# Edits to waits, loads and roundings in a two-layer streaming encoder step on eight cores

## What was changed

The wait for the stored y (y_stored) stands behind the If/Else, and SyncE's other waits stand ahead of its store. The twelve pieces of the band bias are issued by ScalarE, one for each head, not by SyncE. The 1 MB memory input comes in one load in place of two halves, with one semaphore. The orders in which the output stage rounds weight tiles and memory tiles are new. TensorE begins with 9 multiplications of zeros on the prompt cores (6 before) and none on core 7 (3 before). On core 7 the suffix products of a head's high part and of its carry are taken ahead of the wait for the low part. The softmax of layer 1 is normalised right behind its scores on core 7, and on the prompt cores for the last unit, whose scores come one step later. The token norm's sums come behind the third block of values, not the second. The first product of layer 1 waits for h1 tile by tile. Lines of the diff that only drop blank lines are left out.

```diff
-            self.mem_again = (T_HEAD + 13, T_HEAD + 13)
+            self.mem_again = T_HEAD + 13
             self.when = {"s": [2, 3, 4, 5, 5, 6, 7, 8], "t": [4, 4, 5, 6, 7, 7, 8, 9], "v": [5, 6, 7, 7, 8, 9, 10, 10]}
...
             self.bias_at = ("in", 1)
-            self.mem_again = (T_OUT0 + 12, T_OUT0 + 14)
-            self.when = {"s": [2, 3, 5, 6], "t": [4, 5, 7, 8], "v": [5, 6, 8, 9]}
+            self.mem_again = T_OUT0 + 14
+            self.when = {"s": [2, 3, 5, 7], "t": [4, 5, 7, 8], "v": [5, 6, 8, 9]}
             self.groups = [(0, P, 0), (P, CHUNK, 0)]
...
         self.tok_before = (0, 2 * KT)
-        self.hi_behind = ((9,), (10,), (11,), (), (12, 13), (14, 15), (16, 17), (18, 19))
-        self.lo_behind = ((8,), (9,), (10,), (11,), (12, 13), (14, 15), (16, 17), (18,))
-        self.rest_behind = {4: (0, 1), 5: (2, 3), 6: (4, 5, 6, 7)}
-        self.warm = 3 if past else 6
+        self.hi_behind = ((9,), (10,), (11,), (12, 13), (14, 15), (16,), (17, 18), (19,))
+        self.lo_behind = ((8,), (9,), (10,), (11, 12), (13, 14), (15, 16), (17,), (18,))
+        self.rest_behind = {5: (0, 1, 2, 3), 6: (4, 5, 6, 7)}
+        self.warm = 0 if past else 9
         self.norms1 = (1, MH + 1) if past else (2, MH + 2)
...
     turns = {i + 1: (x + "t", g) for i, (x, g) in enumerate(OWN) if x != "out1"}
-    order, scored = [], []
+    order, scored, last = [], [], len(attention_units(sh)) - 1
     for i, x in enumerate(OWN[:-2]):
...
             order.append(turns[i])
-        order += [("n", u) for u in scored]
+        if not sh.past:
+            order += [("n", u) for u in scored if u != last]
         order += [(step, u) for step in ("v", "t") for u, at in enumerate(sh.when[step]) if at == i]
...
                 order.append(gates[1])
+            if sh.past or u == last:
+                order.append(("n", u))
         if not scored:
...
             both(eng, "sync")
+            eng.wait_ge(sems["y_stored"], 32)
...
 SEMAPHORES = (
-    ["consts_in", "tables_in", "gains_in", "masks_in", "bias_in", "x_in0", "x_in1", "x_in2", "x_in3", "res_in", "mem_in0", "mem_in1", "kc_in0", "kc_in1",
+    ["consts_in", "tables_in", "gains_in", "masks_in", "bias_in", "x_in0", "x_in1", "x_in2", "x_in3", "res_in", "mem_in", "kc_in0", "kc_in1",
        "vc_in0", "vc_in1", "pm_in", "wc_in"]
...
         sp.dma_start(gains[:, :, :, :], a["gains"].rearrange("p (c l k) -> p c l k", c=3, l=2)).then_inc(S("gains_in"), 16)
-        for half in range(2):
-            ks = slice(half * KT // 2, (half + 1) * KT // 2)
-            sp.dma_start(mt[:, ks, :], a["mem"][:, ks, :]).then_inc(S(f"mem_in{half}"), 16)
+        sp.dma_start(mt[:, :, :], a["mem"]).then_inc(S("mem_in"), 16)
         for w in range(4):
...
-        def load_mem_half(half):
-            ks = slice(half * KT // 2, (half + 1) * KT // 2)
-            sp.dma_start(mt[:, ks, :], a["mem"][:, ks, :]).then_inc(S(f"mem_in{half}"), 16)
...
                 projected(sp, use)
-            for half in range(2):
-                if w == sh.mem_again[half]:
-                    if not sh.past:
...
-                        sp.wait_ge(S("o_ready"), SBH)
-                    load_mem_half(half)
+            if w == sh.mem_again:
+                if not sh.past:
...
+                    sp.wait_ge(S("o_ready"), SBH)
+                sp.dma_start(mt[:, :, :], a["mem"]).then_inc(S("mem_in"), 16)
             if w == T_OUT0 + 2 * EARLY_OUT:
...
                 sp.dma_start(a["bias_rows"], bias_rows[0:SWH, :]).then_inc(S("bias_out"), 16)
-            t, rest = divmod(w - (T_HEAD + 8), 2)
-            if rest == 0 and 0 <= t < SWT:
...
-                sp.wait_ge(S("bias_out"), 16)
-                src = bass.AP(a["bias_rows"].tensor, 2 * t * REL + CHUNK - 1, [[REL, 2], [-1, CHUNK], [1, KEYS]])
-                sp.dma_start(a["bias_full"][:, t, :].rearrange("(h q) k -> h q k", h=2), src).then_inc(S("bias_full"), 16)
             if w == T_QM + RING and not sh.past:
...
-        store_out(sp, 1)
-        sp.wait_ge(S("y_stored"), 32)
         sp.wait_ge(S("k_stored0"), 16 * SBH // 2)
...
         sp.wait_ge(S("w_stored"), 48)
+        store_out(sp, 1)
...
                 values(("v", g, t), (h,) if sh.past else (h[:, :, 0, :], h[:, :, 1, :]), slice(t * P, (t + 1) * P), P, s)
-                if g == 0 and t == min(1, sh.vblocks - 1):
+                if g == 0 and t == min(2, sh.vblocks - 1):
                     norm_tokens()
...
-            pe.wait_ge(S("sp_lo_done"), hd + 1)
+            def carried(part):
+                for out, src, n in sh.carries:
+                    i = mm(flat[:, out:out + n], minus[:, :], part[:, src:src + n], False)
+                return i
...
+            if sh.past:
+                pe.wait_ge(S("sp_hi_done"), hd + 1)
+            else:
+                pe.wait_ge(S("sp_lo_done"), hd + 1)
             for part in (sp_hi, sp_lo):
+                if sh.past and part is sp_lo:
+                    pe.wait_ge(S("carry_hi_done"), hd + 1)
+                    carried(carry_hi)
+                    pe.wait_ge(S("sp_lo_done"), hd + 1)
                 for c0 in range(0, SB, 512):
...
             pe.wait_ge(S("carry_lo_done"), hd + 1)
-            for part in (carry_hi, carry_lo):
-                for out, src, n in sh.carries:
-                    i = mm(flat[:, out:out + n], minus[:, :], part[:, src:src + n], False)
-            i.then_inc(S("arg_ready"), 1)
+            if not sh.past:
+                carried(carry_hi)
+            carried(carry_lo).then_inc(S("arg_ready"), 1)
...
-        pe.wait_ge(S("h1_ready"), 1)
         for n, (t0, cnt, j, blk) in enumerate(sh.v1):
...
             for k in range(KT):
+                if n == 0:
+                    pe.wait_ge(S("h1_ready"), k + 1)
                 mm(out[0:cnt, 0:P], h1[:, k, t0:t0 + cnt], wt[:, 0, k, :], k == 0)
...
             for k in ks:
-                act.wait_ge(S(f"mem_in{2 * k // KT}"), 16 * (l + 1))
+                act.wait_ge(S("mem_in"), 16 * (l + 1))
                 A(mh_hi[:, k, :], mt[:, k, :], ACT.Copy, scale=gains[:, 2, l, k:k + 1]).then_inc(S("tok_hi"), 1)
...
             ks = slice(half * KT // 2, (half + 1) * KT // 2)
-            act.wait_ge(S(f"mem_in{half}"), 16)
+            act.wait_ge(S("mem_in"), 16)
             squares(mem_sq[:, ks, :], mt[:, ks, :])
...
+        def bias_piece(t):
...
+            src = bass.AP(a["bias_rows"].tensor, 2 * t * REL + CHUNK - 1, [[REL, 2], [-1, CHUNK], [1, KEYS]])
+            act.dma_start(a["bias_full"][:, t, :].rearrange("(h q) k -> h q k", h=2), src).then_inc(S("bias_full"), 16)
...
             A(sig[:, :], z_sb[:, :], ACT.Exp, scale=-1.0).then_inc(S("sig_exp"), 1)
+            bias_piece(hd)
         split_hi(T_OUT0 + RING)
...
             squares(y_sq[:, m, :], yT[:, m, :])
+            if m == 4:
+                round_mem(1, range(0, KT // 2))
             for w in sh.hi_behind[m]:
                 split_hi(T_OUT0 + w)
-            if m in (3, 5):
-                round_mem(1, range(0, KT // 2) if m == 3 else range(KT // 2, KT))
+            if m == 5:
+                round_mem(1, range(KT // 2, KT))
         split_hi(RING_TILES - 4)
...
                 for k in ks:
-                    dve.wait_ge(S(f"mem_in{2 * k // KT}"), 16 * (l + 1))
+                    dve.wait_ge(S("mem_in"), 16 * (l + 1))
                     V.tensor_scalar(mem_h[:, k, :], mt[:, k, :], gains[:, 2, l, k:k + 1], None, ALU.mult).then_inc(S("tok_lo"), 1)
...
                 for k in range(KT):
-                    i = scale_tile(h1, x_res, 0, 1, k, rs[:, 0:NQ])
-                i.then_inc(S("h1_ready"), 1)
+                    scale_tile(h1, x_res, 0, 1, k, rs[:, 0:NQ]).then_inc(S("h1_ready"), 1)
```

## The program it belongs to

```python
for i in range(DEPTH):
    hp = rmsnorm(xp, pre_norm[i])
    hs = rmsnorm(xs, pre_norm[i])
    mk_p, mv_p = project_mem(mem_prompt, mem_norm[i], w_mem_kv[i])
    ...
    # even layers: q, k, v, qm, z from hp @ w_in_a, then sb_attend:
    log_1m = jnp.where(causal, jax.nn.log_sigmoid(-z), 0.0)
    suffix = lax.cumsum(log_1m, axis=3, reverse=True) - log_1m
    a = jnp.where(causal, jnp.exp(jax.nn.log_sigmoid(z) + suffix), 0.0)
    ...
    # odd layers: swa_core, a softmax over a band of keys with bias and sinks
    s = jnp.einsum('bnqhgd,bnkhd->bnhgqk', q, k).astype(jnp.float32) * SWA_HD ** -0.5 + bias
    ...
    om_p = mem_attend(qm_p, mk_p, mv_p)
    om_s = mem_attend(qm_s, cache_mem_k[i], cache_mem_v[i])
    xp = xp + rmsnorm(gate_out(o_p, om_p, z_p, w_out[i]), post_norm[i])
    xs = xs + rmsnorm(gate_out(o_s, om_s, z_s, w_out[i]), post_norm[i])
```

## The kernel as it stood

| what | value |
|---|---|
| time, median of 3 (lowest to highest) | 464.46 us (464.42 to 467.7) |
| the profiled execution: time, span of its slowest core 0 | 466.97 us, 465.4 us |
| spans of cores 0 to 7 | 465.4, 458.6, 462.9, 460.1, 462.7, 458.7, 459.9, 462.6 us |
| granted clock of core 0, mean | 0.984 |
| PE busy on core 0, of the span | 441.8 us, 95% |
| PE busy, 0 to 40 us; 310 to 345 us; 345 to 374 us | 33.78; 33.18; 26.74 us |
| last VectorE instruction on core 0 ends (457.52 + 0.42) | 457.94 us |
| issue of the last store on SyncE's queue (start, length) | 458.00, 0.38 us |

### One profiled run, no edit

One profiled execution on the slowest core, in us unless ns is written; L12 is line 12 of the kernel. 1 busy time (PEld: TensorE's weight loads), 2 busy tenths in 40 slices (PEclk: granted clock), 3 DMA queues, 4 the chain that ended last, 5 costly groups with the idle time before them and its releaser, 6 DMA issues.

```text
span 465.4 us, 8748 instructions; the slowest of 8 cores (458.6 to 465.4 us)
## 1 busy us (share of the span) xinstructions
PE 441.8 (95%) x3086; PEld 394.9 (85%) x3086; DVE 282.2 (61%) x513; ACT 186.3 (40%) x306; POOL 133.5 (29%) x60
## 2 busy tenths in 40 slices
PE   5899999999999999999999999999999989998991
PEld 2899999997999899989999999999889987665661
DVE  3779311344984778777678667788568720565312
ACT  4694412244152544354454543454655200142500
POOL 0000444496250734466444566430000000000000
PEclk9899999999999999999999999999999999998996
DMA  7978322496012743666434344354996999999601
GB/s 211 306 238 249 142 91 92 136 239 214 19 74 92 230 111 105 208 207 198 130 109 121 105 139 138 103 171 152 284 323 216 302 345 337 365 336 306 243 0 29
DMA packets 28556, 86.27 MB, mean 185 GB/s; under 512 B 5348, under 2 KB 8476, under 8 KB 28380
## 3 DMA queue, kind: packets, MB, share of 16 engines
q1 hardware_dynamic: 26252, 85.13, 57.7%
q10 hardware_dynamic: 2256, 0.53, 0.5%
HBM read 82.18 MB, written 4.64 MB: 187 GB/s over the span
## 4 chain that ended last, share of the span: by engine, by line
PE 82%; DVE 6%; DMA 4%; issue 3%; ACT 3%; SPq 0%; DVEq 0%; ACTq 0%
PE ps L728 80%; DMA w_in<-weights 4%; PE ps L731 2%; ACT prompt_w_hi L1210 1%; DVE prompt_w_lo L1496 1%; DVE prompt_mh_lo L1468 1%; DVE prompt_carry_hi L1672 1%; DVE prompt_yT L1456 1%; DVE prompt_h L1456 1%; ACT prompt_prob L1415 0%; DVE prompt_prob L1832 0%; DVE prompt_stat L1836 0%; ACT prompt_y_sq L1213 0%; DVE prompt_rstd L1441 0%; DVE prompt_sb_e L1654 0%
## 5 line engine op out<-in xcount | busy, mean ns | idle before, releaser
L709 POOL TENSOR_TENSOR prompt_w_lo<-w_in,prompt_w_hi 128x1024 fp32r<-128x1024 f32 x56 | 133.3, 2405 | 179.7 <-ACT prompt_w_hi L1210 101.5
L728 PE MATMUL ps<-prompt_h,prompt_w_hi 128*128 128x384 f32 (+1 forms) x448 | 135.5, 376 | 0.0
L1210 ACT ACTIVATE prompt_w_hi<-w_in 128x1024 fp32r<-128x1024 f32 x88 | 90.8, 1051 | 64.4 <-DMA w_in<-weights 64.3
L728 PE MATMUL ps<-prompt_h,prompt_w_lo 128*128 128x192 f32 (+1 forms) x352 | 102.2, 290 | 0.0
L728 PEld LDWEIGHTS ps<-prompt_h,prompt_w_hi 128*128 128x128 f32 x448 | 83.3, 188 | 7.8
L728 PEld LDWEIGHTS ps<-prompt_h,prompt_w_lo 128*128 128x128 f32 x352 | 66.8, 190 | 4.6
L728 PE MATMUL ps<-prompt_w_hi,prompt_h 128*128 128x256 f32 x384 | 68.9, 281 | 0.0
L728 PEld LDWEIGHTS ps<-prompt_w_hi,prompt_h 128*128 128x128 f32 x384 | 59.2, 188 | 0.4 <-issue 0.4
L728 PE MATMUL ps<-prompt_w_lo,prompt_h 128*128 128x256 f32 x192 | 54.1, 282 | 0.0
L1496 DVE TENSOR_TENSOR prompt_w_lo<-w_in,prompt_w_hi 128x1024 fp32r<-128x1024 f32 x32 | 39.0, 1244 | 7.9 <-ACT prompt_w_hi L1210 7.7
L728 PE MATMUL ps<-prompt_u,prompt_w_hi 128*128 128x384 f32 x128 | 37.2, 362 | 1.8 <-DVE prompt_w_lo L1496 1.8
(11 more groups left out here) (192 smaller groups left out, 695.6 us busy)
## 6 DMA issues: line engine op xcount, KB each, us to landing
w_in<-weights SPq DMA_DIRECT2D x88, 512.0 KB, 4.9
prompt_w<-weights SPq DMA_DIRECT2D x26, 1024.0 KB, 19.0
mem_tok<-mem SPq DMA_DIRECT2D x4, 512.0 KB, 7.1
prompt_x_tok<-x SPq DMA_DIRECT2D x4, 512.0 KB, 8.6
bias_full<-bias_rows SPq DMA_DIRECT2D x12, 96.0 KB
prompt_bias<-bias_full SPq DMA_DIRECT2D x1, 1152.0 KB, 22.8
out_mk<-prompt_mem_kT SPq DMA_DIRECT2D x2, 512.0 KB, 12.8
out_mv<-prompt_mem_v SPq DMA_DIRECT2D x2, 512.0 KB, 14.0
```

The lines of the kernel that those rows point to most:

```text
L709: G.tensor_tensor(w_lo[:, s, :, :], w_in[:, s, :, :], w_hi[:, s, :, :].bitcast(F32), ALU.subtract).then_inc(S("w_lo_done"), 1)
L728: return nc.tensor.matmul(out, lhs, rhs, start=start, stop=True, skip_group_check=True)
L1210: A(w_hi[:, w % RING, :, :], w_in[:, w % RING, :, :], ACT.Copy).then_inc(S("w_hi_done"), 1)
```

## Timing with the edit

About level: a run takes 0.44% less time than it did.

The changed kernel takes 463.14 us (median of 12 executions, 462.67 to 464.33). Its ratio to the kernel before is 0.9956, with a 95% interval of 0.994 to 0.9972: about 2.0 us faster (0.0044 of 465), half of the 4.0 that were forecast. Comparisons use undisturbed executions alone; of the first four experiments only one or two such executions each exist, so they rest mainly on their traces.

The account below looks back on a forecast made before the run. TensorE was taken to bound the prompt cores, busy for 441.8 of core 0's 465.4 us. Start 0.8, output stage 0.5, join 1.1 and tail 1.6 sum to 4.0 us: 464.46 to 460.5, range 457.5 to 463.5 in 8 of 10 cases.

Parts of the forecast that it names:

- Start: Beginning of the prompt cores: three more multiplications of zeros save 1.6 us, the single memory load costs 0.8; net 0.8 saved.
- Output stage: TensorE's 2.7 us of waits for w_lo shrink as two weight tiles go ahead of the memory load: 0.5 us saved.
- The strongest risk named: Output stage: ScalarE waits for the whole memory load, two weight tiles unrounded behind it; TensorE starves 5 us more, giving 466.
- Join: Join to layer 1: the 1.3 us wait for h shrinks as the product starts on the first tile; 1.1 us saved.
- Tail: End of every core: other waits ahead of SyncE's last store, branch's end under it; about half of 3.2 us, 1.6 saved.
- the bias pieces should not reach the slowest core: Band bias pieces, moved from SyncE to ScalarE: no effect expected on the slowest core, no saving in the sum.
- the later scores of the last unit: Layer 1, prompt cores: scores of the last unit one step later should not reach the slowest core; no saving counted.
- Core 7 was left out of the sum: Core 7, span 462.6 us: its suffix products and softmax order should not reach the slowest core; no saving counted.

Follow-up runs that it names:

- the first four experiments: Changed kernel with 6 zeros: 463.59 us; last memory remainders ahead of weight tile 17: 460.12; output-stage edit undone: 462.24, 462.05; kernel before with tail edit alone: 463.53.

## Review

### Why the prediction came out too fast

Forecast were 460.5 us, 4.0 less than before; measured were 463.14, about 2.0 less. The main cause is a wait that the edit of the output stage brought out. VectorE's last four memory remainders (what rounding takes off a memory tile) stand in its queue behind a weight tile that ScalarE has not rounded yet. They did so before, where two weight tiles stood ahead and VectorE idled for the same 1.51 us, and it cost nothing, as the first remainder was ready 2.2 us after TensorE began the memory projection of layer 1. The edit brings TensorE there 0.9 us earlier and VectorE 1.4 us later, counted from the start of the output stage: the remainder is ready after 4.5 us, TensorE waits 1.3 to 2.8 us, and on six of seven prompt cores the clock falls behind the pause. With these four instructions moved ahead of that tile and nothing else changed, the kernel took 460.12 us (one execution), and the stretch of the memory projection and join fell from 28.29 to 25.11 us.

- **Start: three more products of zeros were to close a pause and save 1.6 us, the memory in one load to cost 0.8, together 0.8 saved; 1.3 were lost.** The step that failed is the size of the pause, read on core 0 alone. TensorE's pause between the zeros and the first weight tile was 2.55 us there and 2.33 on core 4, but 0.0 to 1.0 us on the other five, 1.15 in the mean; the lower clock behind it, too, was there on cores 0 and 4 only, and the other five had a granted clock of 1.00 over the first 40 us. The three products were priced about right (2.6 us; the zeros took 10.2 us in place of 7.4 in the mean), so they overran the pause. On core 0 all of them took 10.61 us from 4.17 on, and the first tile, rounded by about 12.3, was taken at 14.22. With 6 zeros in the changed kernel the first product came 0.8 us earlier, with the two loads restored as well 1.4 us earlier. The single load cost 0.5 of this, less than the 0.8 forecast: it was whole by 8.0 us on core 0, not by 9.15.
- **Output stage: 0.5 us saved was forecast for two weight tiles that go ahead of the memory load; the edit cost 1.5 on the mean core.** The sign was right inside the stage (0.9 us; on core 0 TensorE's waits for w_lo, the low parts of the weights, fell from 2.7 to 0.7 us) and wrong for the sum, as the new wait lies one stage later: with the whole edit undone the output stage took 1.3 us more and the next 2.8 less. The strongest risk named, TensorE starving behind the later memory load, was of the right kind but named ScalarE's roundings behind the load, where it was VectorE's queue; with the load still in one piece, the new order of that queue took the wait away.
- **Join: 1.1 us was forecast for starting the first product of layer 1 on the first tile of h.** Right. The old wait of 1.3 us is gone, and with the old output stage behind the new join that stretch was 1.3 us shorter than before.
- **Tail: 1.6 us was forecast for waits moved around the last store, 1.1 came.** The edit alone, in the kernel before, was worth 2.4 us (6.74 to 4.32). In the changed kernel ScalarE's last event comes 1.25 to 1.81 us after those of all other engines, and the step that failed is "the bias pieces should not reach the slowest core": with the pieces issued by SyncE again the tail was 4.24 us. They gave 0.5 us in the heads (160.16 to 159.69) for it. Why ScalarE is late is argued only: its last event comes 2.1 to 2.3 us behind its own event before it on all seven cores, and in the last 1.7 us of core 0 two packets of instructions move and no data. The Trainium skill, "Runtime: NRT & Kernel Launch" (Instruction fetch mechanics), says that an engine's instruction memory is refilled in blocks of 16 KiB. The two packets, 0.02 MB together, agree with one such block. That the added issues moved the end of ScalarE's program into another block is a guess, and no run here tells it from another effect of the pieces.
- **Layer 1: the later scores of the last unit were said to give nothing.** The stretch of layer 1 became 0.95 us shorter on each core other than core 0. On core 0 of the kernel before TensorE had this wait in it, which the changed kernel lacks, with one of 0.4 us for the softmax in its place:

```profile
PE ps L728 <- DVE prompt_q L1794: 1.3, 1, 1.3
```

The later scores and the new place of the softmax were not run alone, so that they are the cause is read from the two traces.
- **Core 7 was left out of the sum.** It was the slowest core in 2 of 13 executions of before (up to 464.6 us) and ends at 443 us now. The slowest core of all gained 1.9 us; the slowest of the prompt cores alone gained 1.6 (463.64 to 462.05), so 0.3 us come from core 7. Why the slowest prompt core gained more than the mean one, 1.1 us, was not isolated.

The gains do not add up on the time. Undoing the start gave 1.2 us at the first scores and 0.5 at the end of the same execution (0.9 in the mean of five). Bringing the bias pieces back gave 1.4 us in the last stretch and 1.1 on the mean prompt core, but nothing measurable in the time of 463.23 us, which the slowest core sets. With the start undone, the output stage, the memory projection and the join took 0.7 us back: part of what a faster stage gains is lost in the stages behind it.

### What to carry to other kernels

When work is moved between in-order queues, write down for every item what it waits for, and let none that is ready stand behind one that is not; such an order can be harmless until an edit brings its consumer forward, and a wait that vanishes in one stage may be found in the next. Size a pause of TensorE core by core, with its granted clock: filling it with dummy products costs as much as the dummies overrun. Look at the last event of each engine before a gain at the end is booked, since an engine whose work was long done, and not the last store, may end the run.

### What the runs showed of the hardware

- A pause of TensorE of like length does not always bring the clock down: behind the wait for mh_lo, core 3 kept 1.00 after 2.3 us and core 6 fell after 1.3 us (granted clock 0.94 over 345 to 374 us).
- With twelve more issues in its program, ScalarE finished 1.3 to 1.8 us after the others, though its data work was long done: on core 0 its last activation starts at 453.88 us, its store of y is issued by 455.87, and its last event is at 461.65 us. With the issues in SyncE's program all engines ended together on every core.
- One load of 1 MB for the memory was whole at 8.03 us on core 0, where the second of two halves had landed by 9.15; the first half had been there at 5.8 us. In the mean of the prompt cores ScalarE began on the whole load at 8.3 us, and on the halves at 6.8 and 9.1.
